# Time mixing: four couples of small products as single products of 128 moving columns

**Profiler page.** How to read it: one execution, slowest core, us unless ns; L and a number is a source line. 1 busy time by engine, 2 the same in 40 slices (tenths; PEclk the granted TensorE clock), 3 DMA queues, 4 the chain that set the end, 5 groups by cost and what they waited for, 6 DMA issues and landing times.

```text
span 1937.4 us, 32713 instructions
## 1 busy us (share of the span) xinstructions
PE 1912.2 (99%) x14002; PEld 1646.6 (85%) x14002; DVE 1333.0 (69%) x1755; ACT 837.4 (43%) x1254; POOL 121.1 (6%) x130
## 2 busy tenths in 40 slices
PE   8999999999999999999999999999999999999998
PEld 6877898888788898887989889889987788898897
DVE  5576869576677777767545687767677768777665
ACT  4333744344354344344224443434444645344342
POOL 1055100000000000010000000000002300000000
PEclk9999999999999999999999999999999999999999
DMA  8221402237123233224220233323342113233231
GB/s 271 88 66 66 137 10 80 88 132 128 46 89 108 87 110 109 88 78 140 90 87 23 66 98 98 109 87 109 102 144 88 50 47 106 90 106 109 87 109 44
DMA packets 138831, 182.62 MB, mean 94 GB/s; under 512 B 4917, under 2 KB 103429, under 8 KB 138304
## 3 DMA queue, kind: packets, MB, share of 16 engines
q1 hardware_dynamic: 135392, 168.91, 26.9%
q0 software_dynamic: 3296, 11.63, 2.9%
HBM read 172.66 MB, written 7.34 MB: 93 GB/s over the span
## 4 chain that ended last, share of the span: by engine, by line
PE 94%; DVE 3%; ACT 1%; issue 1%; DMA 0%; SPq 0%; DVEq 0%; ACTq 0%
PE X L1597 20%; PE M L1509 19%; PE M L1510 19%; PE M L1511 19%; PE X L643 3%; PE M L1570 1%; PE M L1571 1%; PE M L1572 1%; PE M L1925 1%; PE X L1902 1%; PE X L1913 1%; PE X L1780 1%; PE X L1749 1%; DMA raw<-in_w_in_dram 0%; PE X L1511 0%
## 5 line engine op out<-in xcount | busy, mean ns | idle before, releaser
L1510 PE MATMUL M<-u,raw_lo 128*128 128x512 f32 x728 | 287.9, 396 | 0.0
L1509 PE MATMUL M<-u,w_hi 128*128 128x512 f32 x728 | 287.9, 395 | 0.0
L1511 PE MATMUL M<-u,w_hi 128*128 128x512 f32 x728 | 286.1, 393 | 0.0
L2021 ACT ACTIVATE w_hi<-raw 128x2048 fp32r<-128x2048 f32 x113 | 215.6, 1908 | 93.5 <-PE M L1511 47.9
L2076 ACT ACTIVATE us<-X 128x256 f32<-128x256 f32 x156 | 60.2, 386 | 426.9 <-PE X L1597 426.9
L2549 DVE TENSOR_TENSOR h<-h,M 128x512 f32<-128x512 f32 x184 | 123.7, 685 | 144.7 <-PE M L1511 144.6
L1597 PE MATMUL X<-t,w_hi 128*128 128x256 f32 x936 | 173.2, 282 | 0.0
L1511 PEld LDWEIGHTS M<-u,w_hi 128*128 128x128 f32 x728 | 137.6, 189 | 32.8
L1509 PEld LDWEIGHTS M<-u,w_hi 128*128 128x128 f32 x728 | 136.8, 188 | 30.8
L1510 PEld LDWEIGHTS M<-u,raw_lo 128*128 128x128 f32 x728 | 136.7, 188 | 29.8
L2399 DVE TENSOR_TENSOR raw_lo<-raw,w_hi 128x2048 fp32r<-128x2048 f32 x57 | 130.3, 2287 | 23.7 <-ACT w_hi L2021 23.7
(11 more groups left out here) (525 smaller groups left out, 4542.2 us busy)
## 6 DMA issues: line engine op xcount, KB each, us to landing
raw<-in_w_up_dram SPq DMA_DIRECT2D x48, 1024.0 KB, 5.4
raw<-in_w_down_dram SPq DMA_DIRECT2D x48, 1024.0 KB, 5.0
raw<-in_w_in_dram SPq DMA_DIRECT2D x12, 1024.0 KB, 8.6
raw<-in_a_w_in_dram SPq DMA_DIRECT2D x12, 1024.0 KB, 5.3
h<-in_x_dram SPq DMA_DIRECT2D x16, 256.0 KB, 4.8
raw<-in_w_mk_dram SPq DMA_DIRECT2D x4, 1024.0 KB, 4.9
raw<-in_w_mv_dram SPq DMA_DIRECT2D x4, 1024.0 KB, 5.2
raw<-in_w_out_dram SPq DMA_DIRECT2D x4, 1024.0 KB, 5.1
```

Source lines behind the costliest of these rows:

```text
L1509: mm(dst, wh, xh, start=start, stop=False)
L1510: mm(dst, wl, xh, start=False, stop=False)
L1511: return mm(dst, wh, xl, start=False, stop=stop)
L2021: nc.scalar.activation(hi_of(n)[:, :, :], raw[:, n % 4], ACT.Copy).then_inc(S["w_hi_ready"], 1)
```

**Old kernel.**

- time, median of 3 runs (lowest to highest): 1936.18 us (1934.95 to 1936.92)
- span of the profiled execution: 1937.4 us
- PE (TensorE matmul) busy: 1912.2 us, 99% of the span
- DVE (VectorE) busy: 1333.0 us, 69%
- ACT (ScalarE) busy: 837.4 us, 43%
- time mixing's products, as the timeline has them: about 235 to 380 us

**Reference program.**

```python
def step(state, inp):
    r_t, w_t, k_t, v_t, kk_t, a_t = inp
    sa = jnp.einsum("bhvk,bhk->bhv", state, -kk_t)
    state = (state * w_t[:, :, None, :]
             + sa[..., None] * (kk_t * a_t)[:, :, None, :]
             + v_t[..., None] * k_t[:, :, None, :])
    y = jnp.einsum("bhvk,bhk->bhv", state, r_t)
    return state, y
```

**Modification.** Four couples of stages that share their stationary operand become one stage each: RKT and AKT become AR (stationary K), TT2 and PT4 become PQ (stationary P2), W and G become WG (stationary TT), MT and RT become MR (stationary W). Each of the 16 matmuls of such a stage has 128 moving columns, 64 from each of two rows of one large SBUF tensor `rw_rows`, in which the tiles now lie as rows; it writes 64 columns in each half of a PSUM bank. The readers stay one per old stage, each reading its half. RBT and X are stored in another order of their 64-column blocks. TT2 on VectorE now waits for ScalarE's copy of PT4. The three order lists are changed to fit, among them the place of the state steps S1 to S6.

```diff
 RW_QUAD_SETS = ((0, 1), (2, 3), (4, 5), (1, 2))
-RW_QUAD = ("L", "RBT", "AKT", "RKT", "MT", "RT", "N", "Y")
+RW_QUAD = ("L", "RBT", "AR", "PQ", "WG", "MR", "N", "Y")
+RW_PART = dict(RKT=("AR", 0), AKT=("AR", 1), TT2=("PQ", 0), PT4=("PQ", 1), W=("WG", 0), G=("WG", 1), MT=("MR", 0), RT=("MR", 1))
...
-def rw_reader(st, hp):
+RW_MM = dict(RW_NO["p"])
+for _hp in range(4):
+    for _x, (_y, _half) in RW_PART.items():
+        RW_MM[(_x, _hp)], RW_BANKS[(_x, _hp)] = RW_MM[(_y, _hp)], RW_BANKS[(_y, _hp)]
+
+
+def rw_readers(st, hp):
 
     if st == "Y":
-        return "d", ("var", hp)
-    return ("a" if (st, hp) in RW_NO["a"] else "d"), (st, hp)
+        return [("d", ("var", hp))]
+    parts = [x for x, (whole, _) in RW_PART.items() if whole == st] or [st]
+    return [("a" if (x, hp) in RW_NO["a"] else "d", (x, hp)) for x in parts]
...
-        y_diff = at(o, "y_diff", [P, 4, T])
-        p_rw = at(o, "p_rw", [P, 14, T])
-        lora = at(o, "lora", [P, RW_W])
-        g_up = at(o, "g_up", [P, RW_W])
-        mixing = o[0]
+        assert RW_W == T
+        rw_rows = at([o[0]], "rw_rows", [P, 50, T])
+        y_diff, p_rw, lora, g_up = rw_rows[:, 0:4, :], rw_rows[:, 4:18, :], rw_rows[:, 18, :], rw_rows[:, 19, :]
+        mixing = arena + 4 * 20 * T
...
-        tm = [[at(o, f"tm{b}_{i}", [P, 4, P]) for i in range(4)] for b in range(2)]
-        mt = [[at(o, f"mt{b}_{i}", [P, T]) for i in range(11)] for b in range(2)]
+        tm = [[rw_rows[:, 20 + 4 * b + i, :].rearrange("p (c f) -> p c f", f=P) for i in range(4)] for b in range(2)]
+        mt = [[rw_rows[:, 28 + 11 * b + i, :] for i in range(11)] for b in range(2)]
...
+            def two_rows(first, second, half, cols):
+
+                return rw_rows[64 * half:64 * half + 64, first:second + 1:second - first, cols:cols + 64]
...
-                         tBd=["d.Bd"], tKd=["d.Kd"], RBT=["d.B", "d.R"], AKT=["d.K", "d.A"], RKT=["d.R", "d.K"],
-                         P2=["d.PT"], PT2=["d.PT"], X=["d.AKT", "a.tV"], TT2=["a.P2", "d.RBT"], P4=["a.PT2", "a.P2"],
-                         PT4=["a.PT2", "a.P2"], TT3=["a.P4", "d.TT2"], P8=["a.PT4", "a.P4"], TT4=["a.P8", "d.TT3"],
-                         Z=["d.TT4"], TT5=["a.Z", "d.T4"], Z2=["d.TT5"], TT6=["a.Z2", "d.T5"], W=["d.TT6", "a.tA"],
-                         G=["d.TT6", "a.X"], MT=["a.W", "a.tBd"], N=["a.G", "a.tBd", "a.tKd"], RT=["a.W", "d.RBT"],
+                         tBd=["d.Bd"], tKd=["d.Kd"], RBT=["d.B", "d.R"], AR=["d.K", "d.A", "d.R"],
+                         P2=["d.PT"], PT2=["d.PT"], X=["d.AKT", "a.tV"], PQ=["a.P2", "a.PT2", "d.RBT"], P4=["a.PT2", "a.P2"],
+                         TT3=["a.P4", "d.TT2"], P8=["a.PT4", "a.P4"], TT4=["a.P8", "d.TT3"],
+                         Z=["d.TT4"], TT5=["a.Z", "d.T4"], Z2=["d.TT5"], TT6=["a.Z2", "d.T5"], WG=["d.TT6", "a.tA", "a.X"],
+                         MR=["a.W", "a.tBd", "d.RBT"], N=["a.G", "a.tBd", "a.tKd"],
...
+                elif st == "AR":
+                    for cp in range(4):
+                        for hh in range(2):
+                            for cpar in range(2):
+                                c = 2 * cp + cpar
+                                last = mm(quad2(st, hp, hh, cpar, cp), fm(rkv(1, hp), hh, c),
+                                          two_rows(4 + hp, mt_row("A", hp), hh, 64 * c), start=True, stop=True)
+                elif st in ("PQ", "WG"):
+                    w_ = sl("P2" if st == "PQ" else "TT", hp)
+                    for hh in range(2):
+                        for cp in range(4):
+                            for cpar in range(2):
+                                if st == "PQ":
+                                    m_ = two_rows(mt_row("TT", hp), mt_row("PT2", hp), cpar, 256 * hh + 64 * cp)
+                                else:
+                                    m_ = two_rows(tm_row(0, hp), mt_row("X", hp), cpar, 128 * cp + 64 * hh)
+                                last = mm(quad2(st, hp, hh, cpar, cp), blk(w_, hh, cp, cpar), m_, start=True, stop=True)
+                elif st == "MR":
+                    for cp in range(4):
+                        for turn in range(2):
+                            for cpar in range(2):
+                                hh = cpar ^ turn
+                                last = mm(quad2(st, hp, cpar, hh, cp), blk(sl("W", hp), hh, cp, cpar),
+                                          two_rows(tm_row(1, hp), mt_row("RBT", hp), cpar, 128 * cp + 64 * hh), start=True, stop=True)
...
+            if st in RW_PART:
+                half = slice(256 * RW_PART[st][1], 256 * RW_PART[st][1] + 256)
...
+        def quad2(st, hp, bank, part, cp):
+            b = RB[RW_BANKS[(st, hp)][bank]].rearrange("p (x c t) -> p c x t", x=2, t=64)
+            return b[64 * part:64 * part + 64, cp, :, :]
...
+                    if op in RW_PART:
+                        go(by_head(sl(op, hp)[:]), rw_pair(op, hp), ACT.Copy)
+                    elif op == "X":
+                        go(by_turn(sl(op, hp)), by_head(rw_bank(op, hp)[:]), ACT.Copy)
...
-                elif op in ("TT2", "TT3", "TT4", "TT5", "TT6"):
+                    go(TTO((by_turn if op == "RBT" else by_head)(s_(op)), rw_pair(op, hp), mask2(m), ALU.mult))
+                elif op == "TT2":
+                    act("PT4", hp)
+                    go(TTO(by_head(s_("TT")), rw_pair(op, hp), by_head(s_("TT")), ALU.add))
+                elif op in ("TT3", "TT4", "TT5", "TT6"):
```

The order lists, in the part that has the state steps of head pairs 0 and 1:

```diff
-    Z2.0.1 X.0.2 TT5.1.3 AKT.1.2 TT6.0.1 Z2.1.2 X.1.3 G.0.1 TT6.1.0 W.0.2 N.0.2 W.1.0 G.1.1 MT.0.1 MT.1.2 N.1.0 S1.0.2 fill.25
-    S1.1.0 S2.0.1 RT.0.1 S2.1.0 S3.0.1 RT.1.2 S3.1.0 S4.0.1 fill.26 S5.0.0 S4.1.1 fill.27 S5.1.0 S6.0.1 kk2.3.2 S6.1.0 Y.0.2
+    TT6.0.1 Z2.1.2 X.1.3 WG.0.2 TT6.1.0 MR.0.1 WG.1.2 N.0.0 fill.25 S1.0.0 MR.1.1 S2.0.1 N.1.2 S3.0.0 S1.1.1 S4.0.0 S2.1.1
+    fill.26 S5.0.0 S3.1.1 fill.27 S6.0.0 S4.1.1 kk2.3.2 S5.1.0 Y.0.2 S6.1.0
```

More of the change, by code:

```diff
@@ L165 @@
 RW_QUAD_SETS = ((0, 1), (2, 3), (4, 5), (1, 2))
-RW_QUAD = ("L", "RBT", "AKT", "RKT", "MT", "RT", "N", "Y")
+RW_QUAD = ("L", "RBT", "AR", "PQ", "WG", "MR", "N", "Y")
+RW_PART = dict(RKT=("AR", 0), AKT=("AR", 1), TT2=("PQ", 0), PT4=("PQ", 1), W=("WG", 0), G=("WG", 1), MT=("MR", 0), RT=("MR", 1))
 RW_PE = """zw.0.0 za.0.1 zw.1.2 za.1.3 fill.9 zw.2.4 za.2.5 zw.3.0 za.3.1 fill.10 dn.0.2 fill.11 fill.12 kk2.0.0 fill.13 fill.14 fill.15
     kk2.1.0 tV.0.1 fill.16 fill.17 tKd.0.2 tBd.0.0 bonus.0.3 tV.1.2 fill.18 kk2.2.1 tKd.1.4 fill.19 fill.20 L.0.1 L.1.2 fill.21
-    tA.0.0 fill.22 bonus.1.2 fill.23 tBd.1.1 RBT.0.2 PT2.0.3 P2.0.1 RBT.1.2 P2.1.3 PT2.1.0 PT4.0.1 TT2.0.2 P4.0.0 PT4.1.3
-    TT2.1.1 P8.0.0 P4.1.2 RKT.0.2 TT3.0.3 P8.1.2 TT3.1.0 TT4.0.1 RKT.1.1 TT4.1.0 Z.0.1 AKT.0.1 Z.1.0 TT5.0.1 fill.24 tA.1.0
-    Z2.0.1 X.0.2 TT5.1.3 AKT.1.2 TT6.0.1 Z2.1.2 X.1.3 G.0.1 TT6.1.0 W.0.2 N.0.2 W.1.0 G.1.1 MT.0.1 MT.1.2 N.1.0 S1.0.2 fill.25
-    S1.1.0 S2.0.1 RT.0.1 S2.1.0 S3.0.1 RT.1.2 S3.1.0 S4.0.1 fill.26 S5.0.0 S4.1.1 fill.27 S5.1.0 S6.0.1 kk2.3.2 S6.1.0 Y.0.2
+    tA.0.0 fill.22 bonus.1.2 fill.23 tBd.1.1 RBT.0.2 PT2.0.3 P2.0.1 RBT.1.2 P2.1.3 PT2.1.0 P4.0.1 PQ.0.2 P4.1.0 PQ.1.1
+    P8.0.1 AR.0.2 TT3.0.0 P8.1.2 TT3.1.3 TT4.0.1 TT4.1.2 Z.0.0 AR.1.2 Z.1.3 TT5.0.1 fill.24 tA.1.0 Z2.0.1 X.0.2 TT5.1.3
+    TT6.0.1 Z2.1.2 X.1.3 WG.0.2 TT6.1.0 MR.0.1 WG.1.2 N.0.0 fill.25 S1.0.0 MR.1.1 S2.0.1 N.1.2 S3.0.0 S1.1.1 S4.0.0 S2.1.1
+    fill.26 S5.0.0 S3.1.1 fill.27 S6.0.0 S4.1.1 kk2.3.2 S5.1.0 Y.0.2 S6.1.0
@@ L173 @@
     Y.1.0 var.0.2 var.1.3 fill.28 tV.2.2 fill.29 fill.30 bonus.2.2 fill.31 gate.0.3 gate.1.0 fill.32 tV.3.1 fill.33 fill.34
-    tKd.2.1 L.2.2 fill.35 tBd.2.1 fill.36 RBT.2.1 P2.2.1 PT2.2.0 RKT.2.1 AKT.2.2 TT2.2.0 P4.2.1 PT4.2.2 L.3.2 TT3.2.0 P8.2.1
-    tA.2.2 fill.37 tBd.3.0 bonus.3.3 tA.3.0 fill.38 tKd.3.0 fill.39 TT4.2.0 P2.3.1 PT2.3.2 Z.2.0 RBT.3.2 P4.3.1 PT4.3.0 TT2.3.2
-    TT5.2.1 P8.3.0 TT3.3.2 Z2.2.1 AKT.3.2 TT4.3.0 TT6.2.1 X.3.2 Z.3.0 X.2.1 RKT.3.2 TT5.3.0 fill.40 Z2.3.0 W.2.1 G.2.3 TT6.3.0
@@ L177 @@
-    MT.2.2 N.2.1 G.3.0 W.3.1 S1.2.2 N.3.2 S2.2.0 MT.3.1 fill.41 S1.3.0 S3.2.1 RT.3.1 S2.3.0 S4.2.1 fill.42 S5.2.0 S3.3.1 RT.2.1
+    tKd.2.1 L.2.2 fill.35 tBd.2.1 fill.36 RBT.2.1 P2.2.1 PT2.2.0 AR.2.2 P4.2.1 PQ.2.1 L.3.2 TT3.2.0 P8.2.1
+    tA.2.2 fill.37 tBd.3.0 bonus.3.3 tA.3.0 fill.38 tKd.3.0 fill.39 TT4.2.0 P2.3.1 PT2.3.2 Z.2.0 RBT.3.2 P4.3.1 PQ.3.1
+    TT5.2.0 P8.3.1 TT3.3.2 Z2.2.0 AR.3.2 TT4.3.1 TT6.2.0 X.3.2 Z.3.1 X.2.3 TT5.3.1 fill.40 Z2.3.1 WG.2.2 TT6.3.0
+    MR.2.1 WG.3.2 N.2.0 fill.41 S1.2.0 MR.3.1 S2.2.1 N.3.2 S3.2.0 S1.3.1 S4.2.0 S2.3.1 fill.42 S5.2.0 S3.3.1
@@ L178 @@
     S6.2.0 S4.3.1 fill.43 S5.3.0 Y.2.1 S6.3.0 fill.44 var.2.0 fill.45 Y.3.0 gate.2.2 var.3.3 fill.46 fill.47 gate.3.2""".split()
 RW_ACT = """zw.0 za.0 sq3.0 zw.1 w.2 za.1 zw.2 za.2 zw.3 za.3 sq.0 dn.0 w.3 dec.0 sq.1 ln.0 rn.0 dc.0 neg.0 w.4 dc.1 dec.1 inc.0 ex.0 tKd.0
-    ex.1 ln.1 rn.1 sq.2 tV.0 neg.1 inc.1 tBd.0 tV.1 tKd.1 w.5 tBd.1 PT2.0 tA.0 P2.0 PT2.1 P2.1 w.6 PT4.0 P4.0 ln.2 rn.2 PT4.1
```

(82 more changed lines are left out.)

**Effect.** About level: a run takes 0.16% more time than it did.

The kernel after takes 1938.68 us (median of 21 runs, 1937.58 to 1941.3), the kernel before 1935.57 us (21 runs, 1933.44 to 1936.92): a ratio of 1.0016 with a 95% interval of 1.0009 to 1.0022. It is slower by about 3 us, by less than the 0.2% that the forecast counted as slower, and outside the forecast's range.

The account below looks back on a forecast made before the run. The prediction took TensorE to bound the kernel where the change acts: about 2.4 us from merging plus 1 us of nameless waits, less 0.7 us of new waits, about 2.7 us saved, giving 1933.5 us, range 1928.5 to 1938.

Parts of the forecast that it names:

- the outcome to which the forecast gave the best chance: Whole kernel: time within 0.2% of before, chance 0.53, against 0.37 for faster and 0.10 for slower.
- A merged product saves 6 ns: TensorE, merged stages: PQ and WG save 0.38 us, AR and MR 0.22 us per head pair, about 2.4 us over four.
- TensorE's nameless waits: TensorE in this stage: waits of 2.0 + 0.9 us may shrink with 512 fewer records and staggered state steps; 1 us counted.
- The new waits cost 0.7 us: TT2 waiting for PT4, and MT delayed by its joint product with RT: 0.7 us lost, as the other head pair fills TensorE.
- The forecast's rival: TT2 behind PT4 shows on every head pair, four times about 1.3 us, plus poorer state steps: near 1941 us; slower had 0.10.
- the staggered state steps: State steps in TensorE's order: with 512 fewer records they may shrink its nameless waits, 1 us counted for both together.

**Why the prediction was wrong.**

The forecast was 1933.5 us, 2.7 us faster; measured were 1938.68 us, 3.1 us slower. That stays within 0.2%, the outcome to which the forecast gave the best chance, but on the other side. The main cause: the merging shortens TensorE's work, but the new order and the joint waits that come with it lengthen the chain of stages by more. With each merged product taken apart again into two and everything else of the change kept, the kernel took 1943.77 us, beside 1936.65 us for the kernel before in that comparison; the kernel after took 1938.68 us, beside 1935.57 us. So the rest of the change costs about 7 us, and the merging gives 4 us of it back by the differences to before, 5 us by the two medians.

Two waits were undone together: the last state step S6 of head pair 1 was put ahead of the output product Y of head pair 0 again, and head pair 2's sum TT2 on VectorE no longer waited for ScalarE's copy PT4. That brought the kernel to 1937.08 us, beside 1937.05 us for before (ratio 1.0004, 0.9995 to 1.0013). In the traces it shortened the time mixing by 1.7 us, more than the 1.3 us that the kernel after had lost against a second execution of before. The timed intervals of this kernel and of the kernel after (1.0009 to 1.0022) overlap a little, so the part of these two waits rests on the traces, one execution of each kernel.

Step by step:

- *A merged product saves 6 ns for each of its 32 trace records where a stage uses two quadrants of the array, 3.5 ns where it uses four, 2.4 us in all.* Right in kind, too large by some 70%. A two-quadrant stage took 1.75 us in place of 1.87 us, a four-quadrant one 0.05 us less than with its products apart: 3.8 and 1.6 ns for each merged record, about 1.4 us over the sixteen stages. The merged record took 54.7 ns, near the forecast's 56, but the old one 29.2 ns and not 31. The forecast divided a stretch of 1.98 us by its 64 records; from start to start these are 29.6 ns apart, a step of 100 ns at the head included.
- *TensorE's nameless waits, for which the profile names no cause, may shrink by 1 us.* Undersized, and they were 3.5 us in the trace that the forecast read, where it counted 2.9 us on two lines and left out 0.6 us on two others. They were 3.4 us in a second execution of before and 2.9 us with the products taken apart; in the kernel after none stands among TensorE's waits of that stretch. That they go with the number of instructions is shown by taking the products apart; that TensorE waits there for its instructions is inferred. The instruction queue moved 111 packets before, 107 after and 111 with the products apart. In the traces of all runs, each of the 21 nameless waits between 225 and 385 us ended 1.20 to 1.59 us after a packet of that queue had landed, where only a tenth of all moments in the dense stretches (245 to 285 and 340 to 367 us) lie so. No run changed the instructions alone. The Trainium skill, "Runtime: NRT & Kernel Launch", section "Instruction fetch mechanics", says that an engine streams its instructions in blocks of 16 KiB and that the cost of crossing a block is mostly hidden. If these are such waits, this trace doesn't agree: they lasted up to 1.1 us.
- *The new waits cost 0.7 us, for the other head pair fills TensorE.* This step failed, and with it the direction: order, waits and banks cost about 7 us and not 0.7 us. TT2 behind PT4 alone cost 0.7 us for head pair 2, where TensorE had nothing else to do. It cost nothing for head pair 3, where PT4 and not TT2 is what the next product needs, and for head pairs 0 and 1 the step was right: TensorE was busy for 15.00 of the 15 us from 250 us on. The forecast's rival, 1.3 us on each of the four head pairs, was no better. The Trainium skill, "PSUM — Partial Sum Buffer", section "PSUM bank collisions raise a hardware error", says why such a wait is there: two engines may not use one bank in the same partitions at once, and the merged product has put both readers' halves into the same banks. No run here shows that error.
- *What the forecast didn't see*: S6 of head pair 1 behind Y of head pair 0. The forecast took the staggered state steps for a gain of TensorE and didn't ask who waits for the last one. VectorE goes on with the preparation of head pairs 2 and 3 only when S6 of head pair 1 is out, and stood idle for 2.05 us there, for 1.08 us in the second execution of before. Y of head pair 0 did end 1.0 us earlier than in that execution, most of it because it had been put ahead of S6; but VectorE's scan for head pair 2 ended 0.95 us later. (Against the execution that the forecast read, with its nameless waits, the scan is level.) With S6 put first again the scan came 0.4 to 1.0 us earlier in three executions.

What stays open: of the nearly 7 us that order, waits and banks take when the products are apart, 3.8 us are lost up to VectorE's scan for head pair 2, 0.9 us on the way to RBT of head pair 3 and 2.1 us from there to the last state step. The runs on the merged kernel named up to 1.0 us in the first of these parts (S6 behind Y), 0.7 us in the second (TT2 behind PT4) and 0.6 us in the third, where the merged product PQ of head pair 3 waited for another reader of the two PSUM banks that it needs; the other 4 us or more are placed but not taken apart. Nor are all 3.1 us of the timed difference located: the traces show 0.6 to 1.3 us in the time mixing and none behind it, and a kernel compared with itself came out 1 us apart.

**What to carry to other kernels.**

Merging two products with a common stationary operand joins their waits, their readers and their banks: list for each half who read it first before, and who must now wait for the other half, and price that beside the saved stream. Where two engines read the halves of one bank, choose for each use which reads first, by what the next product needs. And look past TensorE's list: a step that ends a head pair may be the one that another engine's fixed order hangs on.

**What the runs showed of the hardware.**

With some 500 small records in 15 us TensorE stood still for 2.9 to 3.5 us of the stretch from 225 to 385 us without any named cause, in two executions of the kernel before and with the products taken apart, and hardly at all with 512 fewer records in it (none in the kernel after and in two of its variants, 0.6 us and 0.3 us in two others). All these waits ended 1.20 to 1.59 us after a packet of the instruction queue had landed. Doubling the columns of a 64x64 product was worth about 1.4 us by its stream, and 4 to 5 us in all, these waits among it.
